# Three-tap convolutions: outer taps scaled by ScalarE into a buffer, two wide sums on VectorE

### What is the reference?

```python
def short_conv(x, w, b):
    L = x.shape[1]
    pad = SHORT_CONV // 2
    xp = jnp.pad(x, ((0, 0), (pad, pad), (0, 0)))
    y = b
    for j in range(SHORT_CONV):
        y = y + xp[:, j:j + L] * w[j]
    return y

# hyena_mixer:  pc = short_conv(p, conv_w, conv_b); parts = split(pc, 3)
# mlstm_mixer:  qk = silu(short_conv(qk, conv_w, conv_b)); q, k = split(qk, 2)
# after the mixers: output projection, layer norm, then a dense feed-forward
# (layer 0) or eight experts (layer 1), and another layer norm
```

### Which lines change?

ScalarE now writes, after the two centre taps of a unit, four more pieces: both groups scaled by the left tap, then both scaled by the right tap, into `taps`, the space of the retention queries and keys. Since there is only one such buffer, ScalarE first waits until the convolution before has been finished by VectorE. VectorE adds each side of both channel groups in one sum of 2 x 255 columns, all from SBUF, and waits for each side of its own.

```diff
+        taps = ret[:, 1024:2048].rearrange("p (a q n) -> p a q n", a=2, q=2)
 ...
                     for q in range(2):
                         t = 2 * (i - 1) + q
                         act(cv[:, t, :], b[:, q * L:(q + 1) * L], ACT.Identity,
-                            scale=conv_w[:, t, 1:2], bias=conv_w[:, t, 3:4]).then_inc(cv_c, 1)
+                            scale=conv_w[:, t, 1:2], bias=conv_w[:, t, 3:4])
+                    ac.wait_ge(cv_ev, 5 * l + i - 1)
+                    for a in range(2):
+                        for q in range(2):
+                            t = 2 * (i - 1) + q
+                            ins = act(taps[:, a, q, :], b[:, q * L:(q + 1) * L], ACT.Copy,
+                                      scale=conv_w[:, t, 2 * a:2 * a + 1])
+                        ins.then_inc(cv_c, 1)
 ...
             def conv(l, i):
-                b = bank[UNIT_BANK[POS[i]]]
+                t = 2 * (i - 1)
+                ve.wait_ge(cv_c, 10 * l + 2 * i - 1)
+                right, left = cv[:, t:t + 2, 1:L], cv[:, t:t + 2, 0:L - 1]
+                link(tt(right, right, taps[:, 0, :, 0:L - 1], ALU.add))
                 ve.wait_ge(cv_c, 10 * l + 2 * i)
-                for q in range(2):
-                    t = 2 * (i - 1) + q
-                    ins = stt(out=cv[:, t, 1:L], in0=b[:, q * L:q * L + L - 1], scalar=conv_w[:, t, 0:1],
-                              in1=cv[:, t, 1:L], op0=ALU.mult, op1=ALU.add)
-                link(ins)
-                for q in range(2):
-                    t = 2 * (i - 1) + q
-                    ins = stt(out=cv[:, t, 0:L - 1], in0=b[:, q * L + 1:(q + 1) * L],
-                              scalar=conv_w[:, t, 2:3], in1=cv[:, t, 0:L - 1], op0=ALU.mult, op1=ALU.add)
-                ins.then_inc(cv_ev, 1)
+                tt(left, left, taps[:, 1, :, 1:L], ALU.add).then_inc(cv_ev, 1)
```

### Where does the old version spend its time?

One profiled execution on the slowest core, in us unless ns is written; L12 is line 12 of the kernel. 1 busy time (PEld: TensorE's weight loads), 2 busy tenths in 40 slices (PEclk: granted clock), 3 DMA queues, 4 the chain that ended last, 5 costly groups with the idle time before them and its releaser, 6 DMA issues.

```text
span 1543.7 us, 17732 instructions
## 1 busy us (share of the span) xinstructions
PE 1508.9 (98%) x7078; PEld 1198.3 (78%) x7078; DVE 1353.8 (88%) x1445; ACT 986.6 (64%) x1023; POOL 91.3 (6%) x53
## 2 busy tenths in 40 slices
PE   7999999999999999999999999999999999999997
PEld 5666678878676677888888888888888888888885
DVE  8999778877799968898898989898898898889887
ACT  5233465645312637777777777777777777777775
POOL 0211000000021010000100100100100100100100
PEclk9999999999999999999999999999999999999999
DMA  8312645653532579999999999999999999999991
GB/s 347 147 71 83 237 164 215 265 203 109 223 132 82 193 274 362 379 374 377 388 374 373 385 374 371 388 371 381 382 382 370 380 381 392 384 393 371 397 362 42
DMA packets 45082, 458.36 MB, mean 297 GB/s; under 512 B 4792, under 2 KB 5048, under 8 KB 11840
## 3 DMA queue, kind: packets, MB, share of 16 engines
q1 hardware_dynamic: 39504, 438.78, 72.1%
q0 software_dynamic: 3264, 12.06, 2.8%
q10 hardware_dynamic: 2224, 6.31, 1.1%
HBM read 444.01 MB, written 13.12 MB: 296 GB/s over the span
## 4 chain that ended last, share of the span: by engine, by line
PE 89%; DVE 7%; ACT 2%; issue 1%; DMA 0%; SPq 0%; DVEq 0%; ACTq 0%
PE bank L1299 40%; PE bank L1328 20%; PE bank L1150 5%; PE bank L1162 4%; PE bank L735 3%; PE bank L756 3%; PE bank L1152 3%; PE bank L1307 2%; PE bank L970 1%; PE bank L967 1%; PE bank L705 1%; PE bank L753 1%; PE bank L630 1%; PE bank L907 1%; PE bank L777 0%
## 5 line engine op out<-in xcount | busy, mean ns | idle before, releaser
L2525 DVE TENSOR_TENSOR ring_lo<-ring,ex_up_hi 128x2048 fp32r<-128x2048 f32 x223 | 511.0, 2291 | 63.1 <-ACT ex_up_hi L1742 62.0
L1742 ACT ACTIVATE ex_up_hi<-ring 128x2048 fp32r<-128x2048 f32 x224 | 429.0, 1916 | 105.2 <-PE bank L1299 105.2
L1299 PE MATMUL bank<-ex_up_hi,ex_x_hi 128*128 128x512 f32 x896 | 361.5, 403 | 2.5 <-DVE ring_lo L2525 1.6
L1299 PE MATMUL bank<-ring_lo,ex_x_hi 128*128 128x512 f32 x896 | 350.6, 391 | 0.0
L1299 PE MATMUL bank<-ex_up_hi,ex_x_lo 128*128 128x512 f32 x896 | 349.4, 390 | 0.0
L2698 DVE TENSOR_TENSOR ring_lo<-ring,ex_w_hi 128x2048 fp32r<-128x2048 f32 x111 | 253.2, 2281 | 0.0
L1888 ACT ACTIVATE ex_w_hi<-ring 128x2048 fp32r<-128x2048 f32 x111 | 211.5, 1906 | 0.0
L1299 PEld LDWEIGHTS bank<-ring_lo,ex_x_hi 128*128 128x128 f32 x896 | 168.2, 188 | 36.3
L1299 PEld LDWEIGHTS bank<-ex_up_hi,ex_x_hi 128*128 128x128 f32 x896 | 168.4, 188 | 34.6 <-DVE ring_lo L2525 2.7
L1299 PEld LDWEIGHTS bank<-ex_up_hi,ex_x_lo 128*128 128x128 f32 x896 | 168.8, 188 | 31.0
L1328 PE MATMUL bank<-ex_w_hi,ex_mid_hi 128*128 128x512 f32 x448 | 174.6, 390 | 0.0
(11 more groups left out here) (406 smaller groups left out, 1945.4 us busy)
## 6 DMA issues: line engine op xcount, KB each, us to landing
ring<-moe SPq DMA_DIRECT2D x112, 2048.0 KB, 8.7
ring<-moe SPq DMA_DIRECT2D x112, 1024.0 KB, 8.9
ring<-ffn SPq DMA_DIRECT2D x11, 3072.0 KB, 10.2
win<-w_in SPq DMA_DIRECT2D x12, 2048.0 KB, 12.3
win<-w_out SPq DMA_DIRECT2D x4, 2048.0 KB, 7.9
lnb<-ln SPq DMA_DIRECT2D x4, 1024.0 KB, 6.0
tab<-yT ACTq DMA_DIRECT2D x8, 512.0 KB, 6.3
ring<-tab SPq DMA_DIRECT2D x1, 3072.0 KB, 10.3
```

The lines of the kernel that those rows point to most:

```text
L1299: ins = mm(b[:, :], ex_x[x % 3][x_][:, k, :], (ex_up_hi, lo)[w_][:, k, :], start=(k == 0 and m == 0), stop=(k == KT - 1 and m == 2))
L1742: act(ex_up_hi[:, HS * q:HS * (q + 1), :], wt[:, HS * q:HS * (q + 1), :], ACT.Copy).then_inc(e_uh, 1)
L2525: tt(ring_lo[s][:, half], ring[s][:, half], hi.bitcast(F32), ALU.subtract).then_inc(e_ul, 1)
```

### How long did it take before?

| | |
|---|---|
| time, median of 3 (lowest to highest) | 1546.77 us (1546.53 to 1547.74) |
| the profiled execution | 1545.49 us, span 1543.7 us |
| PE busy | 1508.9 us, 98% |
| DVE busy | 1353.8 us, 88% |
| ACT busy | 986.6 us, 64% |
| chain that ended last | PE 89%, DVE 7%, ACT 2%, issue 1% |
| L1511, ACT, centre tap of one group | x20, median 557 ns |
| L2110, DVE, left neighbour of one group | x20, median 475 ns |
| L2115, DVE, right neighbour of one group | x20, median 479 ns |

### Faster or slower?

Slower: a run takes 0.57% more time than it did.

The changed kernel takes 1553.74 us (median of 6, 1551.59 to 1556.73) where the kernel before takes 1546.37 us in the same rounds. The two medians differ by 7.4 us. The ratio on record is 1.0057, 95% interval 1.0047 to 1.0067, which is 8.8 us; the quotient of the two medians is 1.0048. So the kernel is slower, by 7 to 9 us.

The account below looks back on a forecast made before the run. The prediction saw no single limiting engine in the convolution stretches, but a chain through TensorE, ScalarE and VectorE. Delays of 2.5 us (layer 0) and 1.3 us (layer 1) summed to 3.8 us: 1550.5 us, range 1548.0 to 1552.5.

Parts of the forecast that it names:

- two sums of 2 x 255 columns should take about 0.69 us each: VectorE's convolutions: two pairs at 0.88 us each become two sums at about 0.69 us, the price of a 512-column sum.
- The path: Layer 0, unit 5: taps wait for unit 4's convolution, delaying gate copy and TensorE's transposes, 2.5 us; layer 1 likewise, 1.3 us.
- ScalarE's term: Four more pieces from PSUM cost ScalarE about 1.9 to 2.0 us a unit; two pieces cost 1.02 us.
- The filter sums: Layer 0: table work behind unit 2 comes 1.9 us later, so TensorE gets these sums about 1.1 us late.
- 2.5 and 1.3 us: Predicted delays: layer 0 ends about 2.5 us later, layer 1 loses 1.3 us at unit 5.
- The way to the other side: Slack behind unit 5 in both layers makes late copies free; 0.35 us of about five convolutions remain, 1545.0 us; faster 0.04.
- VectorE's 0.35 us of each convolution: VectorE saves 0.35 us per convolution, worth something only at units 2 and 3 of layer 0 and unit 4 of layer 1.

### Why was the prediction wrong in size?

The changed kernel was slower by 7.4 us between the medians (ratio 1.0057), and the forecast was 3.8 us. The main cause is a collision that the prediction did not have: VectorE's new sums read both operands from SBUF, and three of them were held up while GpSimd's additions of S5 products ran. Moving only three of GpSimd's sixteen additions out of the way brought the changed kernel from a ratio of 1.0057 to 1.0013, so about three quarters of the loss hang on it; the same move in the kernel before gave 1.0002.

- **The step that failed: "two sums of 2 x 255 columns should take about 0.69 us each", taken for all ten convolutions.** The price came from a 512-column sum that read one operand from PSUM. In the changed kernel 17 of 20 sums took that. Three took 2.72, 1.79 and 2.73 us: the left sum of unit 4 in layer 0, the right sum of unit 1 and the left sum of unit 4 in layer 1 (a unit is 512 columns of the input projection). Each started while a GpSimd addition ran (2.35 to 2.86 us) and ended 0.54 to 0.56 us after it. With these additions later all 20 took 0.68 to 0.69 us. The four instructions that were removed had one operand in PSUM, and a pair of them ran beside the same addition in 0.87 us. The Trainium skill, page "SBUF — State Buffer", sections "SBUF: two separate sides" and "Who interferes with whom", says that a VectorE instruction with two SBUF inputs contends with a GpSimd instruction that reads SBUF, and that whoever issues second is blocked until the first is done. The trace agrees: the long sums ended only after the addition, by the times just given.

- **The trace of before had the warning.** Its timeline in layer 0 has an addition of GpSimd and, inside it, a VectorE sum of two SBUF arrays of 4 x 512:

```profile
116.12 2.35 POOL L580 TENSOR_TENSOR ring<-ring 128x1024 f32<-128x1024 f32 x1 [11.40 <-DVE ring L2317]
...
117.20 1.81 DVE L2213 TENSOR_TENSOR ring<-ring 4x512 f32<-4x512 f32 x1 [1.16 <-ACT ring L1587]
```

  That sum ends at 119.01 us, 0.54 us after GpSimd. In the kernel after, where it no longer overlaps GpSimd, the same sum takes 0.68 us. In layer 1 of before a sum of 128 x 512 from SBUF at 502.46 us takes 1.57 us and ends 0.55 us after another addition of GpSimd. These durations would have priced a new sum that meets an addition.

- **The clock was left out.** The prediction passed TensorE's waits on one for one. In layer 0 of the changed kernel TensorE waited 2.67 us for ScalarE's copy of the mLSTM gates, the granted clock fell to 0.50 (1.2 GHz) in that wait and stayed there for the first 5.5 us of the work behind it, and the work up to the last filter copy took 10.28 instead of 7.51 us. In layer 1, after a wait of 2.23 us, the clock was at 0.53 and one unit took 5.40 instead of 3.70 us, of which about 0.6 us reached the end of the stretch (495.30 to 518.82 us, 23.52 us, against 22.93 before). With the additions moved, TensorE waited 0.62 us at the gate copy and the clock stayed at 1.00 there. So in these executions the falls came with the long waits; their price was read from the traces and not measured alone. They are the smaller part, at most 3.4 of the 9.87 us that the two stretches with convolutions took longer in the profiled executions. The fastest of the six executions had a mean granted clock of 0.997, the profiled one of the kernel before 0.998, and it still took 1551.59 us, 5.2 us above the median before.

- **The path was right.** The prediction said that the single tap buffer makes ScalarE wait for unit 4's convolution, that the gate copy and TensorE's second gate transposes stand behind this, and that unit 5 of layer 1 loses in the same way. The traces show this chain. It was to move the transposes by 2.5 us; it moved them by 3.46 us, counted from unit 1's centre taps, and 2.0 us of this is the held sum; with GpSimd's additions later it was 1.42 us. With a second buffer the transposes no longer waited at all.

- **ScalarE's term was over-sized.** Four pieces were put at 1.9 to 2.0 us, twice the price of the two centre pieces. They took 1.57 us, since one such piece has a median of 479 ns, a centre piece with its bias 558 ns, and pieces in a row overlap. The filter sums came 0.73 us late, not 1.1. With GpSimd out of the way layer 0 lost 1.50 us and layer 1 0.56 us, where the prediction had 2.5 and 1.3 us. So the 3.8 us were too much for what they counted, 2.1 us, and too little for what happened. The two errors have opposite signs, and that the forecast of 1550.5 us came within 3.2 us is partly luck.

- **The way to the other side** (slack behind unit 5 and a gain) did not come about: even with a second buffer and the additions later, the ratio was 1.0006 (0.9996 to 1.0016), no gain. VectorE's 0.35 us of each convolution was not seen in the time.

### What carries over to other kernels?

Before an operand of a VectorE instruction moves from PSUM to SBUF, look in the timeline for what GpSimd runs at that moment: here an fp32 sum with both operands in SBUF that started inside a GpSimd addition ended about 0.55 us after it. Look for long single instances of a group, not for its median, and check the trace of before for one that already collides. Where a single buffer ties an engine to the one it feeds, one held instruction stops both, and if TensorE waits behind them the price of its clock can come on top.

### What did the runs show that was not expected?

The hold works in both directions: where VectorE's sum began 0.04 us before GpSimd's addition (102.62 and 102.66 us in the changed kernel), the sum took its 0.69 us and the addition 2.86 us, where it takes 2.36 us elsewhere; at 489.44 us, again 0.04 us behind a sum, it took 2.85 us.

TensorE's clock can fall after a short wait, and not in every run: in the run with two buffers it stood at 0.50 between 96 and 98 us after TensorE had waited 1.34 us, and 32 products took 8.84 instead of 7.15 us; in the changed kernel the same place had a wait of 1.33 us and the clock stayed at 1.00. The changed kernel's times go with the mean clock, 1551.59 us at 0.997 and 1556.73 us at 0.993; that such falls make this spread is not shown, as only one of these executions has a trace.
